# Keys and b in one tile by chunk, and the RWKV products, transpositions and orders that follow from it

## The edit

b and k of a tile go into one tile `keys_b`, by chunk (k, b, b, k), and six things follow from it or come with it. `lab` and `lak` (16 products each) become `lb`: 16 products with the 128 columns of b and k of a chunk as the stationary operand and the 64 of a moving. VectorE reads them with four masked copies into `LB` (before: two masked copies for b, two mask products for k). `tr_b` and `tr_k` become `tr_0` and `tr_1`, one per chunk, and ScalarE copies each out with two instructions. The seats of the blocks move. The last tile's scores `mrb` and `mrk`, before 8 products with 128 stationary and 128 moving columns each, become 16 products with 64 stationary and 128 moving columns each, both parities in one step. Ten products of a constant with itself stand ahead of the transposition of the residual. All orders are new; the core of the diff:

```diff
+RESIDUAL_FILL = 10
...
 PE_TILE = [
-    ("a4", 0), ("as0", 0), ("tr_b", 1), ("a5", 0), ("kv0", 0), ("lab", 1), ("u0", 0), ("ln", 1), ("lak", 1),
-    ("lora", 2), ("a0", 1), ("b0", 1), ("bu0", 0), ("ssq", 2), ("a1", 1), ("b1", 1), ("tr_k", 1), ("kv1", 0),
-    ("as1", 0), ("a2", 1), ("rnT", 2), ("b2", 1), ("rx", 2), ("u1", 0), ("a3", 1), ("b3", 1), ("lakv", 1), ("bu1", 0),
-    ("tr_v", 2), ("b4", 1),
+    ("a3", 0), ("b3", 0), ("tr_1", 0), ("as0", 0), ("b4", 0), ("a4", 0), ("tr_v", 1), ("kv0", 0), ("a5", 0),
+    ("lb", 1), ("u0", 0), ("ln", 1), ("lora", 2), ("bu0", 0), ("a0", 1), ("b0", 1), ("ssq", 2), ("as1", 0), ("a1", 1),
+    ("kv1", 0), ("b1", 1), ("rnT", 2), ("u1", 0), ("rx", 2), ("b2", 1), ("a2", 1), ("lakv", 1), ("bu1", 0),
+    ("tr_0", 1),
...
 DVE_TILE = [
-    ("kt", 1), ("E0", 1), ("G0", 1), ("Lak", 1), ("aa0", 2), ("xw0", 2), ("ET0", 1), ("st0", 0), ("xw2", 2),
-    ("ssm", 2), ("ET1", 1), ("cs", 2), ("dm", 2), ("ET2", 1), ("kk", 2), ("t2", 2), ("ET3", 1), ("st1", 0),
-    ("ET4", 1), ("at", 2), ("k2", 2),
+    ("kt", 1), ("E0", 1), ("G0", 1), ("xw0", 2), ("st0", 0), ("ET0", 1), ("ssm", 2), ("aa0", 2), ("xw2", 2),
+    ("cs", 2), ("ET1", 1), ("dm", 2), ("t2", 2), ("kk", 2), ("ET2", 1), ("k2", 2), ("st1", 0), ("ET3", 1), ("ET4", 1),
+    ("at", 2),
...
-        at0, rt, bt, kt = (r(n, block) for n in ("at0", "rt", "bt", "kt"))
+        at0, rt = (r(n, block) for n in ("at0", "rt"))
+        keys_b = r("keys_b", [P, PAIRS, 2 * CHUNKS, CHUNK])
+        bt = keys_b[:, :, 1:3, :].rearrange("p a c t -> p a (c t)")
+        kt = keys_b[:, :, 0:4:3, :]
...
-        B_tok = [r(f"B_tok{i}", toks) for i in range(2)]
-        K_tok = [r(f"K_tok{i}", toks) for i in range(2)]
+        B_odd = [r(f"B_odd{i}", square) for i in range(2)]
+        KB_tok = [[r(f"KB_tok{i}{c}", toks) for c in range(CHUNKS)] for i in range(2)]
         V_tok = [r(f"V_tok{i}", toks) for i in range(2)]
-        LakT = [[r(f"LakT{b}{i}", square) for i in range(2)] for b in range(2)]
-        r.at -= 2 * KB4 // 4
+        LB.append(r("LB1", [P, 2, PAIRS, CHUNK]))
...
         def seat(g, c, k=0):
 
-            return rows((c + g * (k + 1)) % 2)
+            return rows((c + 1 + g * k) % 2)
+
+        def home(g, c):
+
+            return rows((c + 1 + g) % 2)
 
         def squares(bank_):
 
             return view(bank_[:, 0:PAIRS * CHUNK], PAIRS)
+
+        def per_c(bank_, c):
+
+            return (squares, upper_squares)[c](bank_)
...
-            def b_tok(t):
-
-                if t > 1:
-                    act.wait_ge(s_full, 2 * (t - 1))
-                wait_full(act, "tr_b", t)
-                src, dst = (by_parity(ap) for ap in (view(bank("tr_b")[:], HEADS), B_tok[t % 2]))
-                A(dst[:, :, 0, :], src[:, :, 0, :])
-                for c in range(CHUNKS):
-                    o = A(dst[seat(1, c), :, 1, :], src[rows(c), :, 1, :])
-                o.then_inc(done["B_tok"], 1)
+            def kb(c):
+                def keys_and_b(t):
+                    if t > 1:
+                        act.wait_ge(s_full, 2 * (t - 1))
+                    wait_full(act, f"tr_{c}", t)
+                    src = view(bank(f"tr_{c}")[:], HEADS)
+                    A(KB_tok[t % 2][c][:], src)
+                    A(B_odd[t % 2][rows(c)], src[rows(1 - c), 1::2, :]).then_inc(done["KB_tok"], 1)
+                return keys_and_b
...
             def first_factor(t):
+                need("I0", 2)
+                if t:
+                    dve.wait_ge(lakv_full, t)
                 for g in range(2):
-                    wait_full(dve, f"lab{g}", t)
+                    wait_full(dve, f"lb{g}", t)
                     if t:
                         wait_full(dve, f"x{g}_0", t - 1)
                         wait_full(dve, f"e{g}_0", t - 1)
-                    V.copy_predicated(E0T[g][:], as_bits(level[0]), squares(bank(f"lab{g}"))).then_inc(done["E0"], 1)
-
-            def key_block(t):
-                if t > 1:
-                    dve.wait_ge(lakv_full, t - 1)
-                for g in range(2):
-                    wait_full(dve, f"lak{g}", t)
-                    TT_(LakT[t % 2][g][:], upper_squares(bank(f"lak{g}")), across(strict[:], PAIRS))\
-                        .then_inc(done["LakT"], 1)
+                    for c in range(CHUNKS):
+                        V.copy_predicated(LB[c][:, g], as_bits(first_mask[c]), per_c(bank(f"lb{g}"), c)).then_inc(done["E0"], 1)
...
-            def tr_b(t):
-                need("bt", t + 1)
-                four("tr_b", t, lambda to, a: turned(to, bt[:, a, :]))
-
-            def tr_k(t):
-                need("kt", t + 1)
-                four("tr_k", t, lambda to, a: turned(to, kt[:, a, :]))
+            def tr_(c):
+                def keys_and_b(t):
+                    need("bt", t + 1)
+                    need("kt", t + 1)
+                    four(f"tr_{c}", t, lambda to, a: turned(to, flat(keys_b[:, a, 2 * c:2 * c + 2, :])))
+                return keys_and_b
...
-            def scores(name, keys, queries, *ready, parities=range(2)):
+            def scores(name, keys, ready):
                 def keys_queries(t):
-                    for key, n in ready:
-                        need(key, n if n else t + 1)
-                    for g in parities:
-                        four(f"{name}{g}", t, lambda to, a: product(to, halves(keys, g)[:, a, :],
-                                                                    halves(queries, g)[:, a, :]))
+                    need(ready, t + 1)
+                    need("rt", 1)
+                    for g in range(2):
+                        wait_bank(pe, f"{name}{g}", t)
+                    o = [None, None]
+                    for a in range(PAIRS):
+                        for g in range(2):
+                            for c in range(CHUNKS):
+                                o[g] = product(bank(f"{name}{g}")[rows(c), a * P:(a + 1) * P], halves(keys, g)[:, a, c, :],
+                                               halves(rt, g)[:, a, :])
+                    for g in range(2):
+                        o[g].then_inc(filled(f"{name}{g}"), 1)
...
-            def lab(t):
+            def lb(t):
+
                 need("bt", t + 1)
-                need("at", t + 1)
-                for g in range(2):
-                    wait_bank(pe, f"lab{g}", t)
-                o = [None, None]
-                for a, c, g, cols in blocks():
-                    o[g] = product(squares(bank(f"lab{g}"))[seat(g, c), a, :], halves(bt, g)[:, a, rows(c)],
-                                   halves(at[t % 2], g)[:, a, rows(c)])
-                for g in range(2):
-                    o[g].then_inc(filled(f"lab{g}"), 1)
-
-            def lak(t):
-
                 need("kt", t + 1)
                 need("at", t + 1)
                 for g in range(2):
-                    wait_bank(pe, f"lak{g}", t)
+                    wait_bank(pe, f"lb{g}", t)
                 o = [None, None]
                 for a, c, g, cols in blocks():
-                    o[g] = product(upper_squares(bank(f"lak{g}"))[rows(c), a, :], halves(kt, g)[:, a, rows(c)],
+                    o[g] = product(per_c(bank(f"lb{g}"), c)[:, a, :], halves(keys_b, g)[:, a, 2 * c:2 * c + 2, :],
                                    halves(at[t % 2], g)[:, a, rows(c)])
                 for g in range(2):
-                    o[g].then_inc(filled(f"lak{g}"), 1)
+                    o[g].then_inc(filled(f"lb{g}"), 1)
...
+            def factor(k, g, c, a):
+
+                return ET[(k - 1) % 2][g][seat(g, c, k), a, :] if k else LB[c][seat(g, c), g, a, :]
...
                     for h, a, g, _ in each_head():
                         to = halves(ps[S_BANK], g)[:, a * HEAD:(a + 1) * HEAD]
-                        o = M(to, B_tok[t % 2][seat(g, ch), h, :], U_s[ch][seat(g, ch), a, :], start=False, stop=True,
+                        b = B_odd[t % 2][rows(ch), a, :] if g else KB_tok[t % 2][ch][rows(1 - ch), h, :]
+                        o = M(to, b, U_s[ch][home(g, ch), a, :], start=False, stop=True,
...
+                        for _ in range(RESIDUAL_FILL):
+                            M(ps[RU_BANKS[0]][:, 0:P], ones[:], ones[:], start=True, stop=True)
                         residual_T()
```

More of the change, by code:

```diff
@@ L73 @@
 WARM = 15
+RESIDUAL_FILL = 10
 PE_HEAD = [
[L78 to L82, removed]
+    ("proj", 9), ("proj", 10), ("lora", 0), ("proj", 11), ("ssq", 0), ("proj", 12), ("proj", 13), ("tr_v", 0),
+    ("proj", 14), ("rnT", 0), ("proj", 15), ("rx", 0), ("proj", 16), ("proj", 17), ("proj", 18), ("ln", 0), ("lb", 0),
+    ("lora", 1), ("proj", 19), ("a0", 0), ("b0", 0), ("ssq", 1), ("a1", 0), ("b1", 0), ("tr_0", 0), ("lakv", 0),
+    ("a2", 0), ("rnT", 1), ("b2", 0), ("rx", 1),
 ]
 PE_TILE = [
[4 rows of a table removed]
[4 rows of a table added]
 ]
@@ L114 @@
 DVE_TAIL = [
[5 rows of a table removed]
[5 rows of a table added]
 ]
 ACT_HEAD = [
[5 rows of a table removed]
[7 rows of a table added]
 ]
 ACT_TILE = [
```

(108 more changed lines are left out.)

5 lines of the change are left out of this document (1 added, 4 removed), and 75 rows, old and new, of tables (ACT_HEAD, ACT_TAIL, ACT_TILE, DVE_HEAD).

## What the kernel has to compute

```python
def step(S, inp):
    rt, wt, kt, vt, at, bt = inp
    sa = jnp.einsum('bhij,bhj->bhi', S, at)
    S = S * wt[:, :, None, :] + sa[..., None] * bt[:, :, None, :] + vt[..., None] * kt[:, :, None, :]
    return S, jnp.einsum('bhij,bhj->bhi', S, rt)
...
y = rwkv7_recurrence(r_h, heads(decay), k_h, v_h, -kk, kk * a_h)
...
x = x + jnp.concatenate([attn_out, rwkv_out], axis=-1) @ w_out[l]
h = rms_norm(x, mlp_norm_g[l])
x = x + jnp.square(jax.nn.relu(h @ w_up[l])) @ w_down[l]
return rms_norm(x, final_norm_g)
```

## The kernel as it stood

| | before |
|---|---|
| time, median of 3 runs | 460.7 us (460.14 to 460.83) |
| time of the profiled execution | 458.51 us |
| span of its slowest core (core 4) | 456.8 us; the 8 cores lie between 448.3 and 456.8 us |
| TensorE matmul busy | 428.5 us (94%) |
| VectorE busy | 323.4 us (71%) |
| ScalarE busy | 239.1 us (52%) |
| GpSimd busy | 161.2 us (35%) |
| one tile in the steady stage, core 4 | 20.1 us, from a step to the same step of the next tile |
| TensorE busy from 240 to 280 us, core 4 | 37.98 of 40 us |
| chain that ended last | TensorE 66%, issue 24%, VectorE 7% |

### Profiler output for the unedited kernel

How to read it: one execution, slowest core, us unless ns; L and a number is a source line. 1 busy time by engine, 2 the same in 40 slices (tenths; PEclk the granted TensorE clock), 3 DMA queues, 4 the chain that set the end, 5 groups by cost and what they waited for, 6 DMA issues and landing times.

```text
span 456.8 us, 15102 instructions; the slowest of 8 cores (448.3 to 456.8 us)
## 1 busy us (share of the span) xinstructions
PE 428.5 (94%) x6590; PEld 369.4 (81%) x6590; DVE 323.4 (71%) x501; ACT 239.1 (52%) x416; POOL 161.2 (35%) x181
## 2 busy tenths in 40 slices
PE   5999999999998989999999899999997999999993
PEld 5687888888898977988888898979985788888882
DVE  0983945544898645777777677785479699999993
ACT  3951000000253344656666565649544688787871
POOL 2827886322457351627445463632010000000000
PEclk9799999999999979999999999999999799999998
DMA  7978012111044650000000000010056899999901
GB/s 196 331 261 287 35 46 84 55 46 48 12 166 147 231 187 4 4 4 5 4 5 5 4 4 6 4 50 3 3 184 216 259 317 314 333 344 329 323 6 46
DMA packets 16049, 56.05 MB, mean 123 GB/s; under 512 B 2160, under 2 KB 2160, under 8 KB 15984
## 3 DMA queue, kind: packets, MB, share of 16 engines
q1 hardware_dynamic: 15984, 55.09, 36.7%
HBM read 54.56 MB, written 0.52 MB: 121 GB/s over the span
## 4 chain that ended last, share of the span: by engine, by line
PE 66%; issue 24%; DVE 7%; DMA 1%; ACT 1%; POOLq 0%; POOL 0%; SPq 0%; DVEq 0%; ACTq 0%
PE bank L1591 25%; PE bank L1538 17%; PE bank L1515 4%; PE bank L1510 4%; PE bank L1543 4%; PE bank L1848 2%; PE bank L1838 2%; PE bank L1861 2%; PE bank L1827 2%; DMA w_raw<-in_w_units 1%; DVE w_lo L1197 1%; DVE h_lo L1113 1%; PE bank L1813 1%; DVE zo L1169 1%; PE bank L1688 1%
## 5 line engine op out<-in xcount | busy, mean ns | idle before, releaser
L1197 DVE TENSOR_TENSOR w_lo<-w_raw,w_hi 128x1024 fp32r<-128x1024 f32 x72 | 85.5, 1220 | 6.7 <-ACT w_hi L614 4.4
L614 ACT ACTIVATE w_hi<-w_raw 128x1024 fp32r<-128x1024 f32 x72 | 75.5, 1061 | 18.0 <-PE bank L1921 14.2
L614 ACT ACTIVATE wu_hi<-w_raw 128x1024 fp32r<-128x1024 f32 x20 | 20.8, 1056 | 86.7 <-PE bank L1538 58.9
L914 POOL TENSOR_TENSOR wu_lo<-w_raw,wu_hi 128x512 fp32r<-128x512 f32 (+1 forms) x20 | 42.5, 2126 | 59.0 <-ACT wu_hi L614 58.8
L614 ACT ACTIVATE GX<-bank 128x512 f32<-128x512 f32 (+1 forms) x80 | 39.7, 548 | 21.2 <-PE bank L1591 21.1
L1197 DVE TENSOR_TENSOR ET<-bank,level 128x256 f32<-128x256 f32 x80 | 30.2, 419 | 27.3 <-PE bank L1591 27.2
L973 POOL TENSOR_TENSOR ss<-ss,neg_half 128x1 f32<-128x1 f32 (+1 forms) x3 | 2.8, 928 | 112.3 <-DVE ss L1493 94.9
L1591 PE MATMUL bank<-GX,ET 64*64 64x128 f32 (+1 forms) x1024 | 35.1, 268 | 1.8 <-issue 1.8
L1538 PE MATMUL bank<-h_hi,wu_hi 128*128 128x512 f32 x112 | 34.9, 393 | 0.0
L1538 PE MATMUL bank<-h_lo,wu_hi 128*128 128x512 f32 x112 | 34.5, 389 | 0.0
L1538 PE MATMUL bank<-h_hi,wu_lo 128*128 128x512 f32 x112 | 34.5, 389 | 0.0
(11 more groups left out here) (236 smaller groups left out, 1065.5 us busy)
## 6 DMA issues: line engine op xcount, KB each, us to landing
w_raw<-in_w_rest SPq DMA_DIRECT2D x72, 512.0 KB, 6.8
w_raw<-in_w_units SPq DMA_DIRECT2D x20, 512.0 KB, 9.3
xs<-in_x_t SPq DMA_DIRECT2D x8, 512.0 KB, 11.8
x<-in_x_own SPq DMA_DIRECT2D x1, 512.0 KB, 3.2
gf_s<-in_g_final SPq DMA_DIRECT2D x1, 512.0 KB, 4.9
out<-y_out SPq DMA_DIRECT2D x2, 256.0 KB, 2.2
w2a_s<-in_w2a SPq DMA_DIRECT2D x1, 256.0 KB, 15.4
g_s<-in_g SPq DMA_DIRECT2D x1, 256.0 KB, 15.6
```

What stands on the lines that cost most here:

```text
L614: return nc.scalar.activation(o, i, f, **kw)
L914: G.tensor_tensor(flat(wu_lo[n % UNIT_RING][:])[:, c], w_raw[n % RAW][:, c], flat(wu_hi[n % UNIT_RING][:])[:, c].bitcast(F32), ALU.subtrac ...
L1197: return V.tensor_tensor(o, a, b, op)
```

## Expected

The prediction took TensorE, 94% busy, as the bound and summed +4.6 (joint product), -2.2 (last scores), -2.5 (fill) and -1.5 (new orders) to -1.6 us: 459.2 us, between 454.5 and 464.

## Timing with the edit

Change in run time: -1.0%.

The changed kernel takes 455.54 us, the median of 4 runs (454.52 to 457.23), against 460.75 us of before on the same chip. The ratio is 0.9897, with a 95% interval of 0.9865 to 0.9928: 4.8 us faster by the ratio, 5.2 by the medians. The profiled execution took 454.52 us; its cores span 448.6 to 452.3 us, against 448.3 to 456.8 before.

What follows compares the result with a forecast made beforehand.

Steps and rivals of the forecast that it cites:

- faster as the likeliest way: Whole kernel: faster by over 0.2% at 0.52, within 0.2% at 0.14, slower at 0.34.
- largest term: Joint product in the tiles: 0.6 us more a tile, put into the sum as +4.6 us over eight tiles.
- The fill keeps the clock up: Around the residual sum: ten products sit in TensorE's wait; if the clock stays at 2.4 GHz, some 2.5 us come back.
- The joint product costs TensorE more than two products: Each tile: 32 instructions in 16 pairs, loading 128 stationary columns, take about 1.75 us against 1.15.
- That this cost would show in the time: Tiles: TensorE sets the time, so the joint product's 0.6 us a tile adds 4.6 us over eight tiles.
- The new orders: Steps' order: can win part of TensorE's idle time, about 1 us a tile; counted as 1.5 us less in all.
- The last scores: Last tile's scores: two steps of 1.10 us over four quarters replace four of 1.16 us, about 2.2 us less.
- The other side: First level waits for four masked copies, joint product costs its full load, orders recover nothing, clock falls: 464 us; slower at 0.34.

## Looking back

### Why the prediction was right, and where its sum was wrong

The prediction said 459.2 us, with 454.5 to 464.0 as its range, and faster as the likeliest way. The time is 455.54 us. The direction and the range held; the sum of terms did not come out as put: -1.6 us forecast, -5.2 measured. The range of 9.5 us was wide enough to hold a largest term that was wrong; without that term the others add up to -6.2.

**The main cause.** The largest part is the fill, the ten products ahead of the residual's transposition: with it alone the kernel before took 458.12 us in place of 460.52 (-2.4). With the fill and the new order of the head (projection and first tile) it took 456.79 us (-4.0 in all). What remains to 455.54 us, 1.2 us, is as much as the changed kernel loses when its last scores go back to 128 stationary columns on one row half (456.74 us). The joint product of b and k carries none of the gain that could be seen: with it taken apart the changed kernel took 455.49 us.

**The fill keeps the clock up: right.** The prediction took 2.5 us for it. On core 4 of before, in the five microseconds behind the residual sum the granted clock was 0.50, the 1.2 GHz level, after TensorE had been idle for more than 3 us of the five before; with the fill it is 1.00, and from the first to the last matmul of the MLP the cores take 91.7 us in place of 93.7 in the mean. Added to the kernel before it gave 2.4 us, taken from the changed kernel it cost 1.3 us; in the mean span of the cores it is 2.1 and 1.8 us.

**The joint product costs TensorE more than two products: right, and a little small.** The prediction reckoned that 16 pairs of instructions, bound by loading 128 stationary columns, take 1.75 us against 1.15 for the two steps. The step takes 1.93 us, 0.12 us a pair. (The 0.6 us over eight tiles are 4.8 us, not the 4.6 that it put into its sum.) By the Trainium skill (TensorE: Matmul & The Clock Gate, "LDWEIGHTS (loading the stationary operand)") the load time goes by columns, P / 1.2 ns, which is 107 ns for 128; the trace agrees in kind, with 120 ns a pair for 64 moving columns.

**That this cost would show in the time: the step that failed.** The prediction added 0.6 us over eight tiles, +4.6 us, because TensorE is the bound. Taking the joint product apart made its step 0.8 us shorter in every tile and left the time where it was: 455.49 us, and 451.0 against 451.1 us in the mean span of the cores. Busy time was not the bound of the tiles in that form. The short 64x64 products run at about 16 ns an instruction, weight loads beside them not counted, and TensorE then stands still for 0.2 to 1.4 us inside a step. With the product apart there are 52 such stalls on the 8 cores between 185 and 300 us, and 60 in the kernel before, where TensorE is idle for 2.6 to 4.3 us a core. None ends with a semaphore, and each ends 2.2 to 3.0 us after the start of a 16 KB packet of the instruction queue. The joint product does its work in half the instructions, idle time falls to 0.7 to 1.2 us a core, and by this reading that pays for its longer loads. A filler of two instructions and 1.05 us a tile, added with the product apart, lengthened the five tiles from tile 2 to 7 by 1.0 us in all and took mean idle time from 4.7 to 1.1 us. So the lost time can hold work that has few instructions; that it was lost for want of instructions is read from the trace. The prediction saw the idle time, put it down to the order of the steps, and so counted it apart from the product.

The Trainium skill (Runtime: NRT & Kernel Launch, "Instruction fetch mechanics") describes instructions that arrive in blocks of 16 KiB, 256 instructions each, while the engine works. The packets of the trace have that size, about one in 4 us in the tiles. The page calls the cost mostly hidden; here the stalls show that it is not where the steps are short, and the measurement decides.

**The new orders: 1.5 us forecast, shown for the head alone.** They were to win idle time in the tiles. All of them put on the old products gave nothing: 461.07 us. The head's order, added to the kernel before with the fill, gave 1.3 us more. It acts at the end of the projection, where TensorE had been idle for 2.9 us on every core, 2.2 of them waiting for VectorE's low halves of the weights, and is now idle for 0.1 us; tile 1 starts 1.8 us earlier. With the old products the new tail was 2.3 us longer than the old one. Why was not tried by itself.

**The last scores: right in kind, too large.** 2.2 us were forecast from one old step of 8 instructions at 1.16 us. Put back, with the parities in one step of 1.71 us against 1.05, the old form lengthened the tail by 1.8 us and the time by 1.2 us (0.9 us in the mean span of the cores).

**What was missed.** The seats move, and with them the last level of the inverse: its products read rows (c + 1 + g) and write columns (c + 1 + g), so by the code they use two quarters of the array and not four. The step takes 1.03 us in every tile where 64x64 steps took 0.5 to 0.6. That is about 0.5 us a tile of new work that the prediction did not have. It was read from the code and the trace, and not tried by itself. The five tiles from tile 2 to 7 are in fact longer in the changed kernel, 101.8 us against 99.1 to 100.6 in the four kernels with the old products. The joint product is not the reason, as with it apart they take 102.2 us; the step in two quarters, 2.5 us in five tiles, may be.

**The other side.** What was feared most was that the first level of the inverse would wait for the four masked copies and that the clock would fall all the same. Neither came: TensorE's whole idle time in the tiles is 0.7 to 1.2 us a core, and the clock behind the residual is 1.00.

**The slowest core.** The metric is the slowest of 8 cores, and low clock fell on the cores unevenly before: from its first matmul to its last the MLP took 91.7 to 94.6 us, afterwards 91.7 on all. In the means of the executions the slowest core fell from 459.0 to 453.6 us and the mean core from 455.6 to 451.1. So of 5.4 us some 0.9 come from cores that lie closer together, and the rest is a gain on every core.

**What stays open.** The parts of about 1.2 us each are as large as their intervals. The head's gain is partly lost again by the start of tile 2: that stretch takes 23.5 and 24.4 us in two samples with the old head, and with the new one 24.6, 25.5, 26.0 and 26.5 us with products apart and 24.3, 23.5 and 23.3 with the joint one. In it every kernel has one long stall of the same form, at 161 to 169 us: 0.5 to 1.9 us a core before, 2.0 to 3.9 in the changed kernel, 2.2 to 4.3 in the kernel before with the fill and the new head. Whether the new order of the head makes it longer, and whether the joint product shortens it, no run here tries by itself, and a single execution moves such a stretch by about 1 us.

### What to carry to other kernels

Fewer array cycles bought nothing here where the engine ran out of instructions: before work is shortened, look whether idle time stands inside steps with no releaser, and price a step by its instructions as well as by its columns. A wait that can't be removed may still be filled, so that the stage behind it starts at the full clock. With many cores, judge a change by the slowest, and look at what makes the cores uneven.

### What the runs showed of the hardware

- TensorE in 64x64 fp32 steps, four quarters at once, takes about 0.5 us for 32 instructions, and among such steps it stalls for 0.2 to 1.4 us with no releaser, at other places and of other lengths on each core. In the kernel before all 60 of these stalls between 185 and 300 us end 2.2 to 3.0 us after the start of a 16 KB instruction packet.
- 128 stationary columns on a row half with 64 moving ones, both row halves at work: 60 ns an instruction (32 in 1.93 us), against 16 ns with 64 stationary columns in four quarters (61 instructions in about 1.0 us).
- The step that by its code uses two of the four quarters, 64x64 fp32: 1.03 us for 32 instructions in place of 0.5 to 0.6.
- At about 165 us the changed kernel has one stall of 2.0 to 3.9 us a core without a releaser, and the granted clock from 155 to 185 us is 0.89 to 0.94 on every core. The kernel before has it too, 0.5 to 1.9 us, and the core with the shortest keeps a clock of 1.00. These stalls as well end 2.2 to 2.6 us after an instruction packet. No change here removed them. The timeline of core 4, before and then after:

```profile
167.07 1.34 PE L1591 MATMUL bank<-GX,ET 64*64 64x128 f32 x19 [1.84 <-issue]
```

```profile
164.69 0.45 PE L1605 MATMUL bank<-ET,GX 64*64 64x64 f32 x13 [2.83 <-issue]
```
